# Rounded part and rest of the tokens in one product of 512 columns, in all 296 column-form chunks

### What is the reference?

```python
proj = h @ w_in                              # 2048 -> 3584
x = x + y @ w_out                            # 2048 -> 2048
q = h @ w_pq                                 # routing queries, 2048 -> 2048, then sub-key scores and top 16
act = gelu(h @ u_emb.T)                      # 16384 experts
x = x + (gates * act) @ v_emb
# second layer
proj = rms_norm_2(x, g_mix) @ w_in           # latents, dilated q/k/v and both gates
y_a = o_a @ w_o_mla;  y_b = o_b @ w_o_dil
x = x + (sigmoid(gate0) * y_a + sigmoid(gate1) * y_b) @ w_o
gt, up = split(rms_norm_2(x, g_ffn) @ w_gate_up)
x = x + (silu(gt) * up) @ w_down
```

### What was edited?

In the 296 cols chunks the three products of 256 columns for each 128 x 128 tile of weights become two: the rounded weights against the tokens' rounded part and rest side by side (512 columns), and the rest of the weights against the rounded part (256 columns). The two halves of the bank are added afterwards: ScalarE copies the right half to SBUF, VectorE adds the left half to it. Where ScalarE applied a function straight from the bank, it now does so after that sum (in groups of four tiles for gelu and the second sigmoid). The tokens' two parts are laid out next to each other in SBUF.

```diff
-        h_hi = at("h_hi", HHL, [P, KT, S], F32R)
-        h_lo = at("h_lo", HHL + 16 * KB, [P, KT, S], F32R)
+        h = at("h", HHL, [P, KT, 2, S], F32R)
+        h_hi, h_lo = h[:, :, 0, :], h[:, :, 1, :]
...
+            def stacked_product(name, n, a, ready, drained):
+                g = GEMMS[name]
+                i = g.chunk[n // g.per]
+                hi, lo = w_hi[i % N_SPLIT], w_lo[i % N_SPLIT]
+                open_bank(g.bank[n], drained)
+                e.wait_ge(w_lo_in, i + 1)
+                for t in range(g.tiles):
+                    if n == 0 and t % 4 == 0:
+                        e.wait_ge(*ready[t // 4])
+                    cut = ((n % g.per) * g.tiles + t) * P
+                    both = a[:, t, :, :].rearrange("p a s -> p (a s)")
+                    e.matmul(psum[g.bank[n]][:], hi[:, cut:cut + P], both, start=t == 0, stop=False)
+                    last = e.matmul(psum[g.bank[n]][:, 0:S], lo[:, cut:cut + P], a[:, t, 0, :],
+                                    start=False, stop=t == g.tiles - 1)
+                last.then_inc(mm, 1)
...
-                cols_product("pq", n, h_hi, h_lo, h_groups(1), (qp_in, n + 1))
+                stacked_product("pq", n, h, h_groups(1), (qp_in, n + 1))
...
-                    cols_product(f"u{p}", n, h_hi, h_lo, h_groups(1), (u_act, PT * p + n + 1))
+                    stacked_product(f"u{p}", n, h, h_groups(1), (u_sum, PT * p + n + 1))
...
+            def half_of(dst, name, n):                                    # ScalarE
+                e.wait_ge(mm, GEMMS[name].filled[n])
+                return e.activation(dst, bank_of(name, n)[:, S:2 * S], ACT.Copy)
...
+            def sum_of_halves(dst, name, n):                              # VectorE
+                e.wait_ge(half_in, HALF[name, n])
+                return e.tensor_tensor(dst, bank_of(name, n)[:, 0:S], dst, ALU.add)
...
# ScalarE, routing queries
-                e.activation(qp[n % 2][:], bank_of("pq", n)[:, 0:S], ACT.Copy).then_inc(qp_in, 1)
+                half_of(qp[n % 2][:], "pq", n).then_inc(half_in, 1)
# ScalarE, experts
-                    e.activation(acts[p % 2][:, n, :], bank_of(f"u{p}", n)[:, 0:S], ACT.Gelu_apprx_tanh).then_inc(u_act, 1)
+                    half_of(acts[p % 2][:, n, :], f"u{p}", n).then_inc(half_in, 1)
+                    if n % 4 == 3:
+                        t4 = slice(n - 3, n + 1)
+                        e.wait_ge(u_sum, PT * p + n + 1)
+                        e.activation(acts[p % 2][:, t4, :], acts[p % 2][:, t4, :], ACT.Gelu_apprx_tanh).then_inc(u_act, 1)
# VectorE, routing queries and experts
                 ahead("pq", n)
+                sum_of_halves(qp[n % 2][:], "pq", n).then_inc(qp_in, 1)
                 if n > 1:
                     route_0(n - 2)
...
                     ahead(f"u{p}", n)
+                    act = acts[p % 2][:, n, :]
+                    sum_of_halves(act, f"u{p}", n).then_inc(u_sum, 1)
                     side.step()
# VectorE, feed-forward
+                    tmp, up = g_tmp[i % 4], up_tmp[i % 2]
+                    if n % 2 == 0:
+                        sum_of_halves(tmp[:], f"gu{part}", n).then_inc(silu_sum, 1)
+                    else:
+                        sum_of_halves(up[:], f"gu{part}", n).then_inc(*own.next())
+                        e.wait_ge(dve_step, own.n)
                         e.wait_ge(silu_in, i + 1)
-                        e.tensor_tensor(tmp[:], bank_of(f"gu{part}", n)[:, 0:S], tmp[:], ALU.mult).then_inc(gu_mul, 1)
+                        e.tensor_tensor(tmp[:], up[:], tmp[:], ALU.mult).then_inc(gu_mul, 1)
```

More of the change, by code:

```diff
@@ L146 @@
 N_CHUNKS = len(STREAM)
+STACKED = {"rec", "gate", "g0", "ya", "g1", "pq", "yb", *(f"u{p}" for p in range(PARTS)), "gu0", "gu1"}
+HALF = {}
+for _s, _j in STREAM:
+    if _s in STACKED:
+        for _n in range(_j * GEMMS[_s].per, (_j + 1) * GEMMS[_s].per):
+            HALF[_s, _n] = len(HALF) + 1
 X_ADD = {}
@@ L212, in build @@
         raw_in, w_hi_in, w_lo_in, mm = sems("raw_in", N_RAW), sem("w_hi_in"), sem("w_lo_in"), sem("mm")
+        half_in = sem("half_in")
         x_in, gain_in, ident_in, const_in = sems("x_in"), sem("gain_in"), sem("ident_in"), sem("const_in")
@@ L250, in build @@
         om_mm, om_hi_in, om_lo_in, od_mm, od_hi_in, od_lo_in = sem("om_mm"), sem("om_hi_in"), sem("om_lo_in"), sem("od_mm"), sem("od_hi_in"), sem("od_lo_in")
-        g0_in, g0_sig, ya_mul, g1_in, yb_mul, z_sum, z_hi, z_lo = (sem(n) for n in (
-            "g0_in", "g0_sig", "ya_mul", "g1_in", "yb_mul", "z_sum", "z_hi", "z_lo"))
-        silu_in, gu_mul, ff_hi, ff_lo = sem("silu_in"), sem("gu_mul"), sem("ff_hi"), sem("ff_lo")
+        g0_in, g0_sig, ya_mul, g1_sum, g1_in, yb_mul, z_sum, z_hi, z_lo = (sem(n) for n in (
+            "g0_in", "g0_sig", "ya_mul", "g1_sum", "g1_in", "yb_mul", "z_sum", "z_hi", "z_lo"))
+        silu_sum, silu_in, gu_mul, ff_hi, ff_lo = sem("silu_sum"), sem("silu_in"), sem("gu_mul"), sem("ff_hi"), sem("ff_lo")
         base = (nc.sbuf_base + 63) // 64 * 64
@@ L308, in build @@
         pt_buf = [at(f"pt_buf{b}", a, [P, 4, 2, P]) for b, a in enumerate((o + 30 * KB, SCR + 20 * KB))]
+        rec_sum = [at(f"rec_sum{i}", o + 50 * KB + KB * i, [P, S]) for i in range(2)]
         rope_tmp = [at(f"rope_tmp{i}", o + 50 * KB + 2 * KB * i, [P, 8, 64]) for i in range(2)]
@@ L371, in build @@
         pt2_buf = [at(f"pt2_buf{b}", a, [P, 4, 2, P]) for b, a in enumerate((PA + 54 * KB, SCR + 12 * KB))]
-        om_hi = at("om_hi", PA, [P, H2, S], F32R)
-        om_lo = at("om_lo", PA + 8 * KB, [P, H2, S], F32R)
+        om = at("om", PA, [P, H2, 2, S], F32R)
+        om_hi, om_lo = om[:, :, 0, :], om[:, :, 1, :]
         dk_cols = at("dk_cols", PA + 32 * KB, [P, H2, S])
@@ L377, in build @@
         dist = at("dist", SCR + 8 * KB, [P, 2, 384])
-        od_hi = at("od_hi", PA + 32 * KB, [P, H2, S], F32R)
-        od_lo = at("od_lo", PA + 40 * KB, [P, H2, S], F32R)
+        od = at("od", PA + 32 * KB, [P, H2, 2, S], F32R)
+        od_hi, od_lo = od[:, :, 0, :], od[:, :, 1, :]
         g1_cols = at("g1_cols", SCR + 8 * KB, [P, KT, S])
+        ya_tmp = [at(f"ya_tmp{i}", PA + 48 * KB + KB * i, [P, S]) for i in range(2)]
         hid_hi = at("hid_hi", PA, [P, FF_PARTS[0], S], F32R)
         hid_lo = at("hid_lo", PA + 24 * KB, [P, FF_PARTS[0], S], F32R)
+        up_tmp = [at(f"up_tmp{i}", PA + 52 * KB + KB * i, [P, S]) for i in range(2)]
         g_tmp = [at(f"silu_tmp{i}", PA + 48 * KB + KB * i, [P, S]) for i in range(4)]
@@ L587, in tensor_program @@
             for n in range(LT):
-                cols_product("rec", n, h_hi, h_lo, h_groups(0), (conv, n + 1))
+                stacked_product("rec", n, h, h_groups(0), (conv, n + 1))
                 side.step()
@@ L605, in tensor_program @@
             for n in range(LT):
-                cols_product("gate", n, h_hi, h_lo, h_groups(0), (gate_in, n + 1))
+                stacked_product("gate", n, h, h_groups(0), (gate_in, n + 1))
                 side.step()
@@ L828, in tensor_program @@
             for n in range(KT):
-                cols_product("g0", n, h_hi, h_lo, h_groups(2), (g0_in, n + 1))
+                stacked_product("g0", n, h, h_groups(2), (g0_in, n + 1))
                 side.step()
             for n in range(KT):
-                cols_product("ya", n, om_hi, om_lo, [(om_lo_in, 2), (om_lo_in, 4)], (ya_mul, n + 1))
+                stacked_product("ya", n, om, [(om_lo_in, 2), (om_lo_in, 4)], (ya_mul, n + 1))
                 side.step()
@@ L836, in tensor_program @@
             for n in range(KT):
-                cols_product("g1", n, h_hi, h_lo, h_groups(2), (g1_in, n + 1))
+                stacked_product("g1", n, h, h_groups(2), (g1_sum, n + 1))
                 side.step()
@@ L840, in tensor_program @@
             for n in range(KT):
-                cols_product("yb", n, od_hi, od_lo, [(od_lo_in, 2), (od_lo_in, 4)], (yb_mul, n + 1))
+                stacked_product("yb", n, od, [(od_lo_in, 2), (od_lo_in, 4)], (yb_mul, n + 1))
             z_groups = [(z_lo, 4 * g + 4) for g in range(4)]
@@ L851, in tensor_program @@
                     i = i0 + n // 2
-                    cols_product(f"gu{part}", n, h_hi, h_lo, h_groups(3), (gu_mul, i + 1) if n % 2 else (silu_in, i + 1))
+                    stacked_product(f"gu{part}", n, h, h_groups(3), (gu_mul, i + 1) if n % 2 else (silu_sum, i + 1))
                 ready = [(ff_lo, i0 + min(4 * g + 4, tiles)) for g in range((tiles + 3) // 4)]
@@ L1018, in scalar_program @@
                 ahead("rec", n)
-                e.wait_ge(mm, GEMMS["rec"].filled[n])
-                e.activation(c_cols[:, n, :], bank_of("rec", n)[:, 0:S], ACT.Identity, bias=col("conv_b", n),
-                             scale=col("conv_w", 2 * LT + n)).then_inc(conv0, 1)
+                if n >= 2:
+                    e.wait_ge(conv, n - 1)
+                half_of(rec_sum[n % 2][:], "rec", n).then_inc(half_in, 1)
                 side.step()
@@ L1041, in scalar_program @@
```

(57 more changed lines are left out.)

10 lines of the change are left out of this document (3 added, 7 removed).

### Where does the old version spend its time?

How to read it: one execution, slowest core, us unless ns; L and a number is a source line. 1 busy time by engine, 2 the same in 40 slices (tenths; PEclk the granted TensorE clock), 3 DMA queues, 4 the chain that set the end, 5 groups by cost and what they waited for, 6 DMA issues and landing times.

```text
span 3488.2 us, 50059 instructions
## 1 busy us (share of the span) xinstructions
PE 3361.9 (96%) x21920; PEld 3081.1 (88%) x21920; DVE 1954.4 (56%) x2165; ACT 1439.0 (41%) x1545; POOL 194.6 (6%) x238
## 2 busy tenths in 40 slices
PE   7897999989999999999999999999999999999999
PEld 6686899989898989898987878789998899989997
DVE  5776589975454545454555555545445544444444
ACT  4654444444343434343433444544434433333332
POOL 0000004760000000000000001000000000000000
PEclk8998999999999999999999999999999999999999
DMA  5433444665556555656555553434445455555554
GB/s 197 157 115 127 157 159 169 208 227 197 213 181 217 182 217 183 216 182 217 191 195 212 186 176 139 169 127 151 175 174 200 157 184 183 189 193 183 181 192 169
DMA packets 103402, 632.21 MB, mean 181 GB/s; under 512 B 9872, under 2 KB 26896, under 8 KB 30608
## 3 DMA queue, kind: packets, MB, share of 16 engines
q1 hardware_dynamic: 103184, 629.00, 51.1%
HBM read 610.08 MB, written 18.87 MB: 180 GB/s over the span
## 4 chain that ended last, share of the span: by engine, by line
PE 88%; DVE 6%; ACT 3%; issue 1%; DMA 1%; POOL 0%; POOLq 0%; SPq 0%; DVEq 0%; ACTq 0%
PE bank L428 28%; PE bank L429 28%; PE bank L430 28%; DVE w_lo L1396 2%; ACT w_hi L873 1%; PE bank L665 1%; PE bank L471 1%; DMA g_part<-expert_gates 1%; PE bank L555 1%; DVE lru_half L1489 1%; DVE hot L1768 1%; DVE acts L1806 0%; DVE xn L1425 0%; PE bank L494 0%; POOL small L2071 0%
## 5 line engine op out<-in xcount | busy, mean ns | idle before, releaser
L1396 DVE TENSOR_TENSOR w_lo<-w_raw,w_hi 128x2048 fp32r<-128x2048 f32 (+1 forms) x552 | 1262.9, 2289 | 1159.1 <-ACT w_hi L873 1159.0
L873 ACT ACTIVATE w_hi<-w_raw 128x2048 fp32r<-128x2048 f32 (+1 forms) x552 | 1052.0, 1907 | 677.3 <-PE bank L430 537.1
L428 PE MATMUL bank<-h_hi,w_hi 128*128 128x256 f32 x4480 | 1279.1, 286 | 13.6 <-ACT acts L1158 8.7
L429 PE MATMUL bank<-h_lo,w_hi 128*128 128x256 f32 x4480 | 1271.7, 284 | 0.0
L430 PE MATMUL bank<-h_hi,w_lo 128*128 128x256 f32 x4480 | 1271.4, 284 | 0.0
L428 PEld LDWEIGHTS bank<-h_hi,w_hi 128*128 128x128 f32 x4480 | 864.7, 193 | 14.8 <-ACT acts L1158 8.9
L429 PEld LDWEIGHTS bank<-h_lo,w_hi 128*128 128x128 f32 x4480 | 864.6, 193 | 0.5
L430 PEld LDWEIGHTS bank<-h_hi,w_lo 128*128 128x128 f32 x4480 | 863.9, 193 | 0.0
L428 PE MATMUL bank<-w_hi,hid_e_hi 128*128 128x512 f32 x896 | 349.5, 390 | 5.1 <-DVE w_lo L1396 5.1
L430 PE MATMUL bank<-w_hi,hid_e_lo 128*128 128x512 f32 x896 | 349.3, 390 | 0.0
L429 PE MATMUL bank<-w_lo,hid_e_hi 128*128 128x512 f32 x896 | 349.3, 390 | 0.0
(11 more groups left out here) (261 smaller groups left out, 2693.5 us busy)
## 6 DMA issues: line engine op xcount, KB each, us to landing
w_raw<-in_u_cols SPq DMA_DIRECT2D x128, 1024.0 KB, 4.8
w_raw<-in_v_rows SPq DMA_DIRECT2D x128, 1024.0 KB, 4.8
w_raw<-in_w_gu SPq DMA_DIRECT2D x88, 1024.0 KB, 4.8
w_raw<-in_w_down SPq DMA_DIRECT2D x44, 1024.0 KB, 4.8
w_raw<-in_w_gate SPq DMA_DIRECT2D x40, 1024.0 KB, 4.8
w_raw<-in_w_dil SPq DMA_DIRECT2D x24, 1024.0 KB, 4.8
w_raw<-in_w_out SPq DMA_DIRECT2D x16, 1024.0 KB, 4.8
w_raw<-in_w_pq SPq DMA_DIRECT2D x16, 1024.0 KB, 4.9
```

The source lines that it names most:

```text
L428: e.matmul(ps, st[0], mv[0], start=first, stop=False)
L429: e.matmul(ps, st[0], mv[1], start=False, stop=False)
L873: e.activation(w_hi[i % N_SPLIT][:, 0:n], w_raw[i % N_RAW][:, 0:n], ACT.Copy).then_inc(w_hi_in, 1)
L1396: e.tensor_tensor(w_lo[s][:, 0:n], w_raw[i % N_RAW][:, 0:n], w_hi[s][:, 0:n].bitcast(F32), ALU.subtract).then_inc(w_lo_in, 1)
```

### How fast was the old version?

| | |
|---|---|
| kernel before, median of 3 | 3484.5 us |
| profiled execution, its own time | 3490.03 us |
| its span in the profile | 3488.2 us |
| PE busy, records | 3361.9 us (96%), 21920 |
| PE weight loads busy | 3081.1 us (88%) |
| DVE busy | 1954.4 us (56%) |
| ACT busy | 1439.0 us (41%) |
| POOL busy | 194.6 us (6%) |
| chain of waits that ended last | PE 88%, DVE 6%, ACT 3%, issue 1%, DMA 1% |
| moved by DMA | 632.21 MB, mean 181 GB/s |
| granted clock, mean | 0.982 |

### What did the forecast say?

The prediction took TensorE to bound the kernel almost everywhere (busy 96% of the span). It summed 65 us won, less 10 for routing and 3 for chained stages, to 52 us, so 3432 us, range 3419 to 3452.

### Faster or slower?

The kernel needs nearly the same time, 0.3% less.

The kernel after takes 3476.68 us (median of 11 runs, 3471.38 to 3480.24) against 3486.01 us before (median of 11, 3483.28 to 3490.54): ratio 0.997, 95% interval 0.9961 to 0.9979. It is faster by 9.3 us, where 52 were forecast.

The account below looks back on a forecast made before the run.

Parts of the forecast that it names:

- The columns stay, one matmul in three goes: Each tile of weights in TensorE: 768 columns before and after; one matmul with its weight load of every three goes.
- A tile costs 345.5 ns instead of 359.3, in all 4736 tiles: TensorE, all cols chunks: 13.8 ns less a tile, 0.22 us a chunk, 65 us over 296 chunks.
- VectorE becomes the limit in the routing, 32 chunks that lose 0.1 us each instead of winning 0.22: 16 pq chunks and about as many expert chunks: VectorE 5.8 us against TensorE's 5.5, 10 us off the gain.
- The stages with chains between ScalarE and VectorE cost perhaps another 3 us: Recurrence and attention stages: chains between ScalarE and VectorE grow longer, costing perhaps another 3 us.
- Hidden in feed-forward and most expert chunks: There ScalarE's copy (0.38 us) and VectorE's sum (about 0.42 us) are hidden; splitting takes 1.9 and 2.3 of about 5.5 us.
- The strongest way to a slower kernel, every cols chunk held up by both evictions: In-order waits tie TensorE to both evictions in 296 chunks: 172 us more, 3656 us; chance of slower by over 0.2% 0.05.

### Why was the prediction wrong?

Forecast were 3432 us, in a range of 3419 to 3452: 65 us won by TensorE, 13 lost elsewhere. Measured are 3476.7 us, against 3486.0 before. The direction was right, and the kernel did become faster because TensorE issues one matmul less in three; the gain of 9.3 us is what is left of about 35 us won after about 24 were paid for evictions. With the new copies and sums but the old three products, the kernel took 3512.2 us, 24.4 more than the kernel before (3487.8 beside it) and 35.5 more than the kernel after. Both terms were mis-sized.

- **The columns stay, one matmul in three goes.** Right. A product of 256 columns took 120.0 ns and one of 512 took 226.7, in streams of the kernel before; 256 columns more cost 106.7 ns, which leaves 13.3 ns for each matmul with its weight load beside its columns.
- **A tile costs 345.5 ns instead of 359.3, in all 4736 tiles.** This step failed. The paces were read from streams in which all matmuls are alike, and were added as if they held in alternation. Counting records in a window made the sum 1 ns too low besides: from start to start it is 346.7 ns, against 360.0 before, 13.3 ns less and not 13.8. In alternation TensorE has two steady rhythms, 346.7 and 353.3 ns a tile. gu0 happened to be in the fast one in the profiled execution, and there the forecast was nearly met; u3 to u7, g1 and gu1 were in the slow one and won half. In the profiled execution 2656 tiles were slow, 17.7 us. Most of the rest of the shortfall, from 65 us to 35, is by an estimate from these paces about 2 us for the window count and 8.5 us in u0, u1 and yb, whose 640 tiles are not what those stages wait for. With two extra products of 64 columns ahead of u3 to u7, gu0 and gu1, those expert parts and gu1 ran at 346.7 and the kernel took 3468.2 us, 8.4 less.
- **VectorE becomes the limit in the routing, 32 chunks that lose 0.1 us each instead of winning 0.22.** Right in kind, too small, and partly in the wrong place. A chunk was taken as 5.75 us with 5.4 us of VectorE in it, from the window of 500 to 560 us, where u0's own products fill TensorE. Over all of u0 a chunk took 6.9 us before the change and over u1 7.9, and VectorE was busy in 228 of 245 us over both, about 6.9 us a chunk: it had almost no room, so most of the 0.42 us of a sum (its size was as forecast) is added to each chunk, 0.27 us in u0 and 0.34 in u1. pq, half of the 32 chunks of the forecast, took 108.9 us against 109.1; u0 and u1 became 9.8 us longer and u2 3.1. From pq to u2 that is 12.8 us longer, where the forecast for these 64 chunks amounts to about 4 us shorter (32 x 0.1 - 32 x 0.22). With copies and sums but TensorE's old products u0 and u1 took 247.6 us, against 246.7 with the change and 236.9 before, so with the sums it is no longer TensorE that sets the pace there. With pq, u0 and u1 as before the change, and all else kept, the kernel took 3463.3 us, 13.4 less.
- **The stages with chains between ScalarE and VectorE cost perhaps another 3 us.** This term was too small, and it was put on the wrong stages. The recurrence and the attention cost nothing that the runs show: with the new evictions and the old products the stretch up to pq was 2.1 us shorter than before, and the one from the latents to g1 0.2 longer. But yb alone, the product in front of the last output gate, became 6.9 us longer: its chain of VectorE and ScalarE took 7.08 us a chunk and now takes 8.00, against 5.76 us of TensorE, and two sums a chunk went straight into it. With yb alone as before the change the kernel took 3469.1 us, 7.6 less. The forecast did not look at it by itself, though it is, with ya, a stage with two results a chunk.
- **Hidden in feed-forward and most expert chunks.** Right in the main: with the new evictions and the old three products, the stretch with u3 to u7 took 896.3 us against 896.1 before, and gu0 and gu1 together 2.6 us more, 0.03 us a chunk.
- **The strongest way to a slower kernel, every cols chunk held up by both evictions.** It did not happen: 0.8 us in each of the 80 chunks of u3 to u7 would have been 64 us, and with the new evictions and the old products that stretch took 0.2 more.

The main cause of the measured outcome: the gain is real but small (13.3 ns a tile at best, 6.7 in the more frequent rhythm), and it is largely paid back where VectorE has no room or stands in a chain longer than TensorE's products, from the routing queries (pq) to expert part u2 and in yb: there the new evictions alone add 17.5 and 7.1 us. Which part of the 17.5 is the sum and which the copy and the later gelu was not separated; the share of VectorE's busy time speaks for the sum. Undoing the change in pq, u0, u1 and yb, and putting two small products ahead of u3 to u7, gu0 and gu1, brought the kernel to 3449.1 us, 27.6 less than the change whole and 38 less than before. Two things stay open: why TensorE has two rhythms, and why the stages ahead of pq took anything between 379 and 387 us in the kernels of this study.

### What carries over to other kernels?

An engine that is idle on the average is not idle in every stage. Before moving work to it from TensorE, list the stretches where it has no room left, each over the whole of a stage and not by one window of it, or where a result's chain is longer than the product beside it, and leave the change out there. Price a mixed stream of instructions from a mixed stream; a sum of paces of uniform streams was 6.7 ns in 353 too good here in the slow rhythm, which was half of the gain. Take a pace from start to start, as the records counted in a window include those at its two ends. And where the whole gain is a few ns an instruction, count records in long windows at full clock in each stage after the change, as the stages may not agree.

### What did the runs show of the hardware?

- TensorE, on alternating matmuls of 512 and 256 columns of float32 in its rounded form, with a weight load for each, at granted clock 1.00 (2.4 GHz), holds one of two rhythms, 346.7 ns a pair (350, 343 in turn, or 347 throughout) or 353.3 (349, 350, 361 in turn), for as long as nothing interrupts it: 766 tiles in gu0. The same stage was fast in one execution (1444 records in 250 us) and slow in those of three other kernels in which it was not touched (353.3 ns a tile; 1417 records in two of them). g1, untouched as well, was slow in the execution in which gu0 was fast (398 records in 70 us) and fast in one in which gu0 was slow (406). Three matmuls of 256 columns on the same buffers took 360 ns in both windows read, from start to start without a change (832 gaps of 120 ns each). Straight behind a stream of 512 columns (u3 to u7 and gu1) the pair fell into the slow rhythm every time, in each of three kernels; two products of 64 columns between them led to the fast one in these 6 stages of 6, in each of two kernels. In gu0, entered behind waits, the same two products led to the slow one in one of these kernels and to the fast one in the other. Why there are two is open.
- gu0 in the slow rhythm took 4.9 us more (283.5 against 278.6 us), which is more than half of the spread of 8.9 us among the 11 runs of the kernel after; that it explains the spread was not shown, as the rhythm in ten of the 11 is not known.
- From 256 to 512 columns the pace rises by 226.7 - 120.0 = 106.7 ns, 256 columns at 2.4 GHz; what is left is 13.3 ns a matmul. The Trainium skill, page "TensorE: Matmul & The Clock Gate", section "Back-to-back issue gap", gives 2.5 ns beyond the columns for an isolated matmul at the higher clock, and says that in a stream of weight loads and matmuls both set the spacing. The 13.3 ns measured are more than 2.5 and so fit the second statement, but no run here shows the share of the weight load in them, nor an isolated matmul. The Trainium skill has, in the same section, about 131 ns for such a stream at 512 columns; here it took 226.7 ns.
